# Moving Fourier low parts ahead of a modulation chunk, loading four panels earlier, and waiting per tile in an output projection

### What is the reference?

```python
mod_x = silu(c) @ ada_w + ada_b                      # 6 x 1024 modulation values
hx = modulate(rmsnorm(x, norm1_g), sh1, sc1)
fx, qlx, kvlx, krx, gx = split_proj(hx @ w_in)       # Fourier input, latents, rope keys, gates
f_mix = fft2(fx, over tokens and the 128 channels of a group, "ortho").real
att = latent_attention(q(qlx), k(kvlx, krx), v(kvlx))
y = sigmoid(g_f) * (f_mix @ w_fourier) + sigmoid(g_a) * (att @ w_mla_o)
x = x + g1 * (y @ w_out)                             # "wout"
x = x + g2 * square(relu(modulate(rmsnorm(x)) @ w_up)) @ w_down
```

### What was edited?

In "f" VectorE multiplies chunk 19 after the low parts `Flo` instead of before them. SyncE asks for fewer late chunks between the panels (a table says how many behind each), asks for gate panel load 0 and then chunks 22 and 23 at the start of "gates", and asks for the first two panel loads of "dft" (panels 4 and 5 of that stage, as loads run four panels ahead) before it waits for the stores and loads the tables of that stage. The order of "dft" on TensorE has P4 and P5 ahead of C0. A head tile behind a rope tile waits for ScalarE's copy out of PSUM instead of for the low part. The first tile of "wout" waits for the merged tiles one by one.

```diff
+LATE_CHUNKS = {"lat": (2, 2, 2, 2), "f": (2, 1, 0, 1)}
-DFT_ORDER = (("P", 0), ("P", 1), ("P", 2), ("P", 3), ("C", 0), ("P", 4), ("P", 5), ("S", 0), ("P", 6), ("P", 7),
+DFT_ORDER = (("P", 0), ("P", 1), ("P", 2), ("P", 3), ("P", 4), ("P", 5), ("C", 0), ("S", 0), ("P", 6), ("P", 7),
              ("C", 1), ("S", 1), ("C", 2), ("S", 2), ("C", 3), ("S", 3))
...
                         load_panel(stage, 4, 0, j)
-                        for _ in range(2):
-                            if c < 24:
-                                sp.wait_ge(S("ada_used"), c - 9)
-                                ada_chunk(c, c % 2)
-                                c += 1
+                        for _ in range(LATE_CHUNKS[stage][j]):
+                            sp.wait_ge(S("ada_used"), c - 9)
+                            ada_chunk(c, c % 2)
+                            c += 1
             if on("gates"):
+                load_panel("gates", 20, 0, 0)
+                for c in (22, 23):
+                    sp.wait_ge(S("ada_used"), c - 9)
+                    ada_chunk(c, c % 2)
...
-                    for j in {1: (1, 2, 3), 7: (9, 10, 11)}.get(t, (gate_place(t),)):
+                    for j in {0: (), 1: (1, 2, 3), 7: (9, 10, 11)}.get(t, (gate_place(t),)):
                         load_panel("gates", 20, 0, j)
...
             if on("dft"):
+                for j in range(2):
+                    load_panel("dft", 8, 0, j)
                 for n in (14, 15):
                     sp.wait_ge(S(f"pr_stored{n % 2}"), stored_by(n))
...
                 head_qk(0)
-                for j in range(4):
+                for j in range(2, 4):
                     load_panel("dft", 8, 0, j)
-                    if j == 0:
+                    if j == 2:
                         head_rates(0)
...
+                    elif PREP[n - 1][0] == "rope":
+                        pe.wait_ge(S("pr_rope"), 4 * PREP[n - 1][1] + 1)
                     else:
                         pe.wait_ge(S("pr_lo"), n)
...
-                pe.wait_ge(S("y_lo"), 8 + PRIMED["y_lo"])
                 for j, (kind, x) in enumerate(WOUT):
                     if kind == "w":
                         wh, wl = wout_panel(j)
-                        done(blocks(pair(pe, "wout", 8, 0, x), wh, wl, Yhi, Ylo, range(KT), True, True))
+                        done(blocks(pair(pe, "wout", 8, 0, x), wh, wl, Yhi, Ylo, range(KT), True, True,
+                                    ready=(lambda k: pe.wait_ge(S("y_lo"), k + 1 + PRIMED["y_lo"])) if x == 0 else None))
                         continue
...
-                for c in range(8, 20):
+                for c in range(8, 19):
                     late_ada(c)
                 for tt_ in range(KT):
                     dve.wait_ge(S("rows_hi"), tt_ + 1)
                     sub(Flo[:, tt_, :], ps[:, tt_ * HALF:(tt_ + 1) * HALF], Fhi[:, tt_, :], S("f_lo"))
+                late_ada(19)
```

### Where does the old version spend its time?

How to read it: one execution, slowest core, us unless ns; L and a number is a source line. 1 busy time by engine, 2 the same in 40 slices (tenths; PEclk the granted TensorE clock), 3 DMA queues, 4 the chain that set the end, 5 groups by cost and what they waited for, 6 DMA issues and landing times.

```text
span 3141.4 us, 37191 instructions
## 1 busy us (share of the span) xinstructions
PE 2971.8 (95%) x14854; PEld 2456.3 (78%) x14854; DVE 1496.1 (48%) x2276; ACT 921.0 (29%) x1604; POOL 1044.8 (33%) x458
## 2 busy tenths in 40 slices
PE   7999999999999999999999999998999999999996
PEld 3786778888787888888887877786887877777785
DVE  5833138887624314132224453546146566654545
ACT  5122326664113101010101112303145455543302
POOL 1333241001585444344444443242421212112242
PEclk9999999999999999999999999998999999999998
DMA  5534573221533111111111211111341121211112
GB/s 236 184 128 149 193 242 86 71 71 52 183 114 108 47 47 47 53 47 47 47 53 40 67 54 48 41 47 28 102 128 49 53 60 54 54 48 48 34 47 87
DMA packets 118659, 258.84 MB, mean 82 GB/s; under 512 B 47292, under 2 KB 69340, under 8 KB 114288
## 3 DMA queue, kind: packets, MB, share of 16 engines
q1 hardware_dynamic: 118512, 256.81, 25.3%
HBM read 212.30 MB, written 45.97 MB: 82 GB/s over the span
## 4 chain that ended last, share of the span: by engine, by line
PE 73%; DVE 16%; ACT 5%; issue 2%; DMA 2%; SPq 1%; POOL 1%; ACTq 0%; DVEq 0%; POOLq 0%
PE ps L423 22%; PE ps L425 21%; PE ps L424 21%; ACT tmp L1735 3%; DVE tmp L2459 2%; PE ps L1265 2%; PE ps L1632 2%; DVE acc L2263 2%; DVE tmp L2897 2%; DVE Ea L2236 2%; PE ps L1618 1%; PE ps L1253 1%; DMA raw<-in_w 1%; DVE Z L2239 1%; DVE mx L2681 1%
## 5 line engine op out<-in xcount | busy, mean ns | idle before, releaser
L830 POOL TENSOR_TENSOR whi<-raw,onesf 128x1024 fp32r<-128x1024 f32 x191 | 368.7, 1930 | 1949.1 <-PE ps L425 1875.1
L423 PE MATMUL ps<-Hb_hi,whi 128*128 128x512 f32 x1424 | 574.4, 403 | 17.4 <-DVE Y L2654 5.9
L425 PE MATMUL ps<-Hb_hi,wlo 128*128 128x512 f32 x1424 | 556.7, 391 | 0.0
L424 PE MATMUL ps<-Hb_lo,whi 128*128 128x512 f32 x1424 | 556.3, 391 | 0.0
L832 POOL TENSOR_TENSOR wlo<-raw,whi 128x1024 fp32r<-128x1024 f32 x191 | 514.7, 2695 | 15.0
L423 PEld LDWEIGHTS ps<-Hb_hi,whi 128*128 128x128 f32 x1424 | 268.8, 189 | 69.7 <-issue 14.1
L425 PEld LDWEIGHTS ps<-Hb_hi,wlo 128*128 128x128 f32 x1424 | 268.0, 188 | 58.1
L424 PEld LDWEIGHTS ps<-Hb_lo,whi 128*128 128x128 f32 x1424 | 269.0, 189 | 48.0
L1735 ACT ACTIVATE tmp<-tmp,mx 128x1280 f32<-128x1280 f32 (+2 forms) x192 | 187.2, 975 | 105.8 <-DVE mx L2897 90.5
L1735 ACT ACTIVATE tmp<-ps 64x256 f32<-64x256 f32 (+2 forms) x97 | 57.8, 596 | 545.5 <-PE ps L425 472.3
L423 PE MATMUL ps<-Uhi,whi 128*128 128x512 f32 x512 | 199.2, 389 | 0.0
(11 more groups left out here) (455 smaller groups left out, 5813.2 us busy)
## 6 DMA issues: line engine op xcount, KB each, us to landing
raw<-in_w SPq DMA_DIRECT2D x201, 512.0 KB, 3.3
adas<-in_ada SPq DMA_DIRECT2D x16, 1024.0 KB, 4.9
raw<-in_w SPq DMA_DIRECT2D x44, 256.0 KB, 3.9
adaE<-in_ada SPq DMA_DIRECT2D x4, 2048.0 KB, 23.0
gate_d<-gst SPq DMA_DIRECT2D x16, 512.0 KB, 2.7
v_d<-VS SPq DMA_DIRECT2D x2, 4096.0 KB, 14.2
ncB<-cum_d SPq DMA_DIRECT2D x16, 512.0 KB, 3.6
Vx<-v_d SPq DMA_DIRECT2D x16, 512.0 KB, 4.3
```

What stands on the lines that cost most here:

```text
L423: nc.tensor.matmul(o, wh, xh, start=start, stop=False)
L424: nc.tensor.matmul(o, wh, xl, start=False, stop=False)
L425: return nc.tensor.matmul(o, wl, xh, start=False, stop=stop)
L830: nc.gpsimd.tensor_tensor(whi[b][:, 0:w], raw[b][:, 0:w], onesf[:, 0:1].to_broadcast([P, w]), ALU.mult).then_inc(S("split_hi"), 1)
```

### How fast was the old version?

| | |
|---|---|
| time, median of 3 runs | 3137.75 us (3135.36 to 3137.85) |
| profiled execution: its own time | 3143.2 us |
| its span | 3141.4 us |
| mean granted clock of TensorE | 0.985 of full |
| TensorE matmuls busy | 2971.8 us, 95% |
| VectorE / ScalarE / GpSimd busy | 1496.1 / 921.0 / 1044.8 us |
| chain that ended last, TensorE's share | 73% |

### Faster or slower?

Run time stayed within half a per cent, down by 0.15%.

| | before | changed |
|---|---|---|
| time, median of 20 runs each | 3137.9 us (3134.9 to 3141.97) | 3133.6 us (3126.73 to 3136.82) |
| ratio | | 0.9985, 95% interval 0.9979 to 0.9991 |
| profiled execution: its own time | 3143.2 us | 3127.34 us |
| its span | 3141.4 us | 3125.5 us |
| mean granted clock in it | 0.985 | 0.987 |

The account below looks back on a forecast made before the run. TensorE, busy for 95% of the span, was taken to bound the kernel; savings of 3 + 4 + 6 = 13 us of 3137.75 gave about 3125 us, range 3119 to 3134.

Parts of the forecast that it names:

- First term: After the Fourier input projection: moving one modulation chunk behind the low parts should return about 3 of a 3.8 us wait.
- Second term: Fourier stage: asking early for two panels saves 4 of 5.4 us, as panels 6 and 7 queue behind table loads.
- Third term: Output projection: starting on seven ready tiles, enough for 16 us of matmuls, saves 6 of a 6.5 us wait.
- The early release of the rope bank: Head tile behind a rope tile: releasing the bank early was claimed to touch no wait of any size.

### Why the forecast of 13 us came out as 4

The forecast was 3125 us (3119 to 3134), from three terms: 3 us behind the Fourier input, 4 in the Fourier stage, 6 ahead of the output projection. The time lies inside the range because the range is wide: the gain is a third of the forecast, and the terms did not come out as summed.

**Main cause.** The moved modulation chunk costs more than it returns. With chunk 19 alone put back ahead of the Fourier low parts and all the rest of the change kept, the kernel took 3126.4 and 3128.3 us in two comparisons, against 3133.6 and 3134.7 with the chunk moved: by the ratios to the kernel before on the same chip, 0.9956 (0.9943 to 0.9970) and 0.9971 (0.9962 to 0.9981) without the move, 0.9985 (0.9979 to 0.9991) and 0.9984 with it, the move costs 4 to 9 us, and the rest of the change is worth 7 to 12. The second interval overlaps those with the move slightly. The traces place the loss: from the end of the Fourier input to the latent norm (GpSimd's first gate split to TensorE's norm matmuls) both traces with the chunk put back take 37.8 us, six traces with it moved 42.4 to 48.4, and two of the kernel before 45.0 and 40.7. Where the change was to earn 3 us it earned nothing that these traces show.

**First term, "one chunk moved behind them should return about 3 us": the step that failed.** Three things were wrong in it.

- The price was one execution's. The 3.8 us wait is 0.9 us in a second trace of the kernel before, where VectorE begins the low parts 4.4 us sooner, and 0.8 us in both traces of the changed kernel with the chunk put back. In three of these four traces there was about 1 us to earn.
- What the chunk was moved in front of was left out. VectorE's sum of the latent squares stands next in its program, and TensorE wants the squares only ten blocks of gate matmuls (13.6 us) later. It waited 3.4 to 3.5 us there in the four traces that kept this order and the earlier loads. When the sum was put ahead of the chunk, TensorE waited 5.4 us at the latent norm instead: chunks 19 to 23 all have to be done by then. The order on VectorE decides where TensorE waits.
- The earlier loads of the query panels put GpSimd's splits beside the moved chunk: 11.7 us there, 6.6 us with the loads as before, 3.96 us for the same chunk where it ran with GpSimd idle (146.36 to 150.3 us with the chunk put back).

The wait also costs the clock. In the four traces with the 3.4 us wait the granted clock fell in the following stretch, worth 3.5 to 8.5 us each; in both traces with the chunk put back it was full from 130 to 215 us. The length of a wait alone does not set this price: waits of 5.4 us (sum of squares first) and 4.5 us (loads as before) were followed by 3.4 us each. Over all runs the time lost to the clock, span less span times mean granted clock, is 47.1 and 49.3 us with the chunk moved and 40.6 and 42.2 us with it back; this difference of 5 to 9 us is most of what the move costs. Not all of it need lie in this stretch: summed over stretches of 20 us, the rest of the span lost 38 to 45 us in the four traces with the chunk moved, 38 and 40 in the two with it back.

**Second term, two Fourier panels asked for early, "I count 4 of the 5.4 us": mis-sized, it is about 0.** The mechanism was named, panels 6 and 7 queue behind the table loads, but priced at 1.4 us. Panel 6, asked for at 422.65, was split from 438.31, and TensorE waited 4.8 and 5.2 us for it, against 3.9 + 1.5 and 3.5 + 1.5 before. With the two panels asked for ahead of the loads of attention head 0 the wait was 1.0 us and the kernel took 3129.1 us.

**Third term, "6 us" ahead of the output projection: 4.2 us.** The 6.5 us wait is gone. (The "16 us of matmuls" on the seven ready tiles were 12.0 us in the trace before, 841.93 to 853.90, still more than the wait.) But the residual input is loaded only behind the last merged low part, for 15 us, and VectorE can't empty the first PSUM bank before; TensorE, earlier by the 6.5 us, ran into that at its third tile and waited 2.3 us. With the input's first tile loaded alone that wait was gone, though the time (3130.7 us) does not show clearly what this is worth.

**"The early release of the rope bank touches no row of any size": wrong.** The list of waits puts two waits down to "issue", 5.8 us in all with 3.8 the longest. The other, 2.1 us (at 312.68 us in the first trace), stands at the first key tile behind a rope tile, in both traces of the kernel before and in none with the early release. The sum put this at nothing. No run took this edit back alone, so its worth is read from the traces only.

**The sum.** By the two traces of the kernel before, the waits that the change touches were 18.7 and 15.5 us; those left or new in the changed kernel are 3.4 + 4.8 + 2.3 = 10.5. That leaves 5 to 8 us, and the mean of span times granted clock fell by 5 to 7 us (3088.7 to 3090.0 before, 3083.1 to 3083.9 after). "Nothing between these stages is paced by a clock of its own, so the gains should add" was wrong in substance: in each of the three stages a second chain stood right behind the one that was shortened, and the clock behind the first new wait took back part of what was left.

### What carries over to other kernels?

Before pricing a wait that a reordering takes away, look at who reads the next result of the engine on which work was moved; a chunk put behind one result stands in front of the next. Take the price of a small wait from two traces, and compare kernels by span times granted clock beside their times, since a wait of 3 us can cost as much again in clock. When a load is asked for sooner, check which engine then runs beside which, and which loads fall behind.

### What did the runs show of the hardware?

VectorE's chunk instruction with two SBUF inputs is slowed by GpSimd, the low part that reads PSUM and SBUF is not. The first row is of the chunks in the changed kernel (ns min, median, max), the second of the low parts in the second trace with the chunk put back, which run beside GpSimd's splits:

```profile
L2272 DVE SCALAR_TENSOR_TENSOR acc<-adas,silc,acc x112: 483/485/2569, 79.3 to 185.7; 128x256 f32<-128x256 f32 x112
```

```profile
L2245 DVE TENSOR_TENSOR Flo<-ps,Fhi x8: 677/678/683, 150.4 to 154.6; 128x512 fp32r<-128x512 f32 x8
```

The 2569 ns are 2084 more than the 485 that most of these take, and one split instruction takes 1.0 to 2.5 us. The Trainium skill, page "SBUF — State Buffer", section "SBUF: two separate sides", says that VectorE and GpSimd share a pair of ports as an exclusive lock: an instruction of VectorE with two SBUF inputs, against one of GpSimd that reads SBUF, waits for the whole of the other if that started first. The two rows agree with it.
